# The short-convolution mixer reordered: next tile's first block before the output projection, and norm sums by additions on GpSimd and VectorE

**Profile.** One profiled execution on the slowest core, in us unless ns is written; L12 is line 12 of the kernel. 1 busy time (PEld: TensorE's weight loads), 2 busy tenths in 40 slices (PEclk: granted clock), 3 DMA queues, 4 the chain that ended last, 5 costly groups with the idle time before them and its releaser, 6 DMA issues.

```text
span 3118.2 us, 54435 instructions; the slowest of 8 cores (3114.3 to 3118.2 us)
## 1 busy us (share of the span) xinstructions
PE 3055.5 (98%) x18808; PEld 1689.6 (54%) x18808; DVE 1877.4 (60%) x2902; ACT 1187.4 (38%) x1824; POOL 529.0 (17%) x726
## 2 busy tenths in 40 slices
PE   6999999999999999999999999998999999999998
PEld 2454444555455545555777777664555545554556
DVE  3666666662486258614466665667775587548744
ACT  2343333440344044402455454556442354224421
POOL 0000000000000000002666666673000000000000
PEclk9999999999999999999999999999999999999999
DMA  9343131554256435543101010141635566444523
GB/s 195 112 115 115 61 133 50 104 128 100 51 129 173 89 56 135 150 110 113 22 17 30 15 31 14 23 116 35 130 76 132 117 98 154 132 109 88 149 71 73
DMA packets 68168, 292.32 MB, mean 94 GB/s; under 512 B 10304, under 2 KB 43968, under 8 KB 48704
## 3 DMA queue, kind: packets, MB, share of 16 engines
q0 software_dynamic: 16224, 124.26, 22.6%
q1 hardware_dynamic: 49968, 147.35, 14.8%
q10 hardware_dynamic: 1712, 17.23, 1.4%
HBM read 329.93 MB, written 81.58 MB: 132 GB/s over the span
## 4 chain that ended last, share of the span: by engine, by line
PE 94%; DVE 2%; ACT 1%; issue 1%; DMA 1%; POOL 0%; another core or an unknown queue 0%; DVEq 0%; ACTq 0%; SPq 0%; POOLq 0%
PE bank L922 19%; PE bank L930 19%; PE bank L952 16%; PE bank L836 11%; PE bank L1131 10%; PE bank L1138 5%; PE bank L850 4%; PE bank L1007 3%; PE bank L1163 2%; PE bank L1189 2%; PE bank L1078 1%; DMA vecs_sb<-vecs 1%; PE bank L812 0%; PE bank L797 0%; DVE C_hn L1707 0%
## 5 line engine op out<-in xcount | busy, mean ns | idle before, releaser
L922 PE MATMUL bank<-F_xn,F_w 128*128 128x458 bf16 (+2 forms) x3168 | 677.2, 357 | 5.5 <-DVE F_t L1749 3.7
L930 PE MATMUL bank<-F_xn,F_w 128*128 128x456 bf16 (+2 forms) x3168 | 676.1, 357 | 0.0
L952 PE MATMUL bank<-F_a,F_wd 128*128 128x456 bf16 (+2 forms) x2640 | 512.3, 355 | 0.0
L922 PEld LDWEIGHTS bank<-F_xn,F_w 128*128 128x128 bf16 x3168 | 309.1, 98 | 311.1 <-issue 14.2
L930 PEld LDWEIGHTS bank<-F_xn,F_w 128*128 128x128 bf16 x3168 | 310.0, 98 | 301.4
L1396 ACT ACTIVATE F_t<-F_t 128x456 f32<-128x456 f32 x378 | 220.2, 582 | 597.3 <-DVE F_t L1749 597.1
L952 PEld LDWEIGHTS bank<-F_a,F_wd 128*128 128x128 bf16 x2640 | 257.2, 97 | 250.3
L1788 DVE TENSOR_TENSOR F_a<-bank,F_t 128x456 bf16<-128x456 f32 x378 | 238.7, 631 | 224.4 <-ACT F_t L1396 222.0
L1131 PE MATMUL bank<-C_hn,C_w 128*128 128x512 bf16 x1536 | 360.7, 379 | 2.3 <-DVE C_kt L1932 2.3
L836 PE MATMUL bank<-A_xn,A_wci 128*128 128x458 bf16 (+2 forms) x1728 | 343.6, 358 | 3.5 <-DVE A_xn L1637 3.0
L445 POOL DMA_DIRECT2D F_w<-ffn_up x66 | 35.0, 531 | 1633.9 <-PE bank L930 1440.5
(11 more groups left out here) (143 smaller groups left out, 2615.6 us busy)
## 6 DMA issues: line engine op xcount, KB each, us to landing
F_w<-ffn_up POOLq DMA_DIRECT2D x66, 1024.0 KB, 9.2
F_wd<-ffn_down POOLq DMA_DIRECT2D x24, 1408.0 KB, 11.8
F_x<-x_d SPq DMA_DIRECT2D x15, 1832.0 KB, 8.0
x_d<-A_x ACTq DMA_DIRECT2D x9, 1832.0 KB, 5.8
x_d<-F_x SPq DMA_DIRECT2D x9, 1832.0 KB, 9.6
A_x<-x_tiles SPq DMA_DIRECT2D x8, 1832.0 KB, 11.3
x_d<-D_xs SPq DMA_DIRECT2D x6, 1832.0 KB, 6.7
C_w<-attn_qkv POOLq DMA_DIRECT2D x12, 768.0 KB, 7.8
```

Of the source, the lines that this page charges most:

```text
L922: mm = e.matmul(bank[cu % 2][:, 0:n + 2], lhsT=w[:, c, q * 128:(q + 1) * 128], rhs=b["xn"][:, c, m0:m0 + n + 2], start=(c == 0), stop=(c = ...
L930: mm = e.matmul(bank[UB[cu % 3]][:, 0:n], lhsT=w[:, c, (2 + q) * 128:(3 + q) * 128], rhs=b["xn"][:, c, 1 + m0:1 + m0 + n], start=(c == 0), ...
L952: mm = e.matmul(bank[DB[u % 3]][:, 0:n], lhsT=b["wd"][wn % 2][:, c, q * 128:(q + 1) * 128], rhs=b["a"][:, c, m0:m0 + n], start=(c == 0), s ...
```

**Timings so far.**

| | before |
|---|---|
| median time | 3124.78 us |
| runs | 3122.94 to 3707.27 us (3 runs) |
| profiled execution, its own time | 3120.02 us |
| span of the profiled core | 3118.2 us |
| spans of the 8 cores | 3114.3 to 3118.2 us |
| PE, DVE, ACT, POOL busy | 98%, 60%, 38%, 17% of the span |
| PE on the chain that ended last | 94% of the span |

**Task.**

```python
def rmsnorm(x, w):
    xf = x.astype(jnp.float32)
    y = xf * lax.rsqrt(jnp.mean(xf * xf, axis=-1, keepdims=True) + EPS)
    return (y * w.astype(jnp.float32)).astype(x.dtype)

def short_conv_mixer(xn, w_in, conv_w, w_out):
    b_g, c_g, h = jnp.split(xn @ w_in, 3, axis=-1)
    return (b_g * dwconv3(c_g * h, conv_w)) @ w_out
...
    for i in range(DEPTH):                      # DEPTH = 2
        h = rmsnorm(x, norm_w[i, 0])
        if i % N_MIXERS == 0:
            x = x + short_conv_mixer(h, conv_in[j], conv_w[j], conv_out[j])
        else:
            x = x + dilated_attention(h, attn_qkv[j], attn_out[j], rel_bias)
        h = rmsnorm(x, norm_w[i, 1])
        x = x + conv_ffn(h, ffn_up[i], ffn_conv_w[i], ffn_conv_b[i], ffn_down[i])
    return rmsnorm(x, final_norm)
```

**Patch.**

- Order on TensorE: block 0 of tile i + 1 now comes ahead of the output projection of tile i; blocks 1 to 7 follow it. VectorE and ScalarE are reordered to match: the next tile's normalized input is written between the gates of blocks 5 to 7, and the residual additions stand behind block 0 of the next tile.
- First norm: for tiles 2 to 8, GpSimd adds the 8 chunks of squares (7 additions, `sum_sq`), and one matmul with ones sums the partitions, ahead of group (5, 2).
- Second norm: for all tiles but the last, VectorE adds the 8 chunks (7 additions, `dve_A_sum`, three behind block 2 and four behind block 3), and one matmul follows, ahead of group (4, 1).
- `A_h` has two buffers, `A_y` a spare chunk for block 0 of odd tiles; buffers move in memory to make room.

```diff
-        A_h = at(149984, "A_h", [128, KC, AW], BF16)
-        A_y = at(157312, "A_y", [128, KC, AW], BF16)
...
+        A_h = [at(149248, "A_h0", [128, KC, AW], BF16), at(221920, "A_h1", [128, KC, AW], BF16)]
+        A_y = at(156576, "A_y", [128, KC + 1, AW - 2], BF16)
...
+        def a_hi(i):
+            return 0 if i == NA - 1 else (i + 1) % 2
+
         def a_hn(i):
-            return packed(A_h, a_sz[i])
+            return packed(A_h[a_hi(i)], a_sz[i])
+
+        def wait_h_out(e, i):
+            e.wait_ge(a_ho[a_hi(i)], 16 * sum(a_hi(j) == a_hi(i) for j in range(i + 1)))
+
+        def a_y(ti, c):
+            return A_y[:, KC if c == 0 and ti % 2 else c, 0:a_sz[ti]]
...
+            def sum_sq(i):
+                W = a_sz[i] + 2
+                e.wait_ge(a_sq, i + 2)
+                e.wait_ge(a_xn, 8 * i)
+                for k in range(7):
+                    if k:
+                        e.wait_ge(a_cs, 7 * (i - 2) + k)
+                    e.tensor_tensor(out=A_sq[:, 0, 0:W] if k == 6 else A_rstd[:, 0:W], in0=A_rstd[:, 0:W] if k else A_sq[:, 0, 0:W],
+                                    in1=A_sq[:, k + 1, 0:W], op=ALU.add).then_inc(a_cs, 1)
+
+            for i in range(2, 5):
+                sum_sq(i)
             e.wait_ge(c_ebo, 16)
             f_load_w(e, 0, 0)
             f_load_w(e, 0, 1)
+            for i in range(5, NA):
+                sum_sq(i)
             pool_F0(e)
...
             e.wait_ge(a_ln, min(i + 2, NA))
-            if i == NA - 1:
+            if i >= NA - 2:
                 e.wait_ge(a_ln2, i)
+            if i < NA - 1:
+                e.wait_ge(a_ch, 7 * (i + 1))
+                e.matmul(bank[7][:, 0:a_sz[i]], lhsT=ones[:, :], rhs=a_hn(i)[:, 0, :], start=True, stop=True).then_inc(a_st2, 1)
+                return
             for c in range(KC):
                 mm = e.matmul(bank[7][:, 0:a_sz[i]], lhsT=ones[:, :], rhs=a_hn(i)[:, c, :], start=(c == 0), stop=(c == KC - 1))
             mm.then_inc(a_st2, 1)
...
                     e.wait_ge(a_ln2, i - 1)
+                    e.wait_ge(a_cs, 7 * (i - 1))
+                    e.matmul(bank[7][:, 0:a_sz[i] + 2], lhsT=ones[:, :], rhs=A_sq[:, 0, 0:a_sz[i] + 2], start=True, stop=True).then_inc(a_st, 1)
+                    return
                 for c in range(KC):
...
-            stats(0)
-            for ti in range(NA):
-                T = a_sz[ti]
-                W = T + 2
-                for q in range(24):
-                    if ti and q == 9:
+            def project(ti, k):
+                W = a_sz[ti] + 2
+                if ti == 0 and k in (0, 1, 2, 4, 6):
+                    e.wait_ge(a_wci[(0, 1, 2, 2, 3, 3, 4, 4)[k]], 16)
+                for j in range(3):
+                    if ti and (k, j) == (4, 1):
                         pe_A_stats2(e, ti - 1)
-                    u = 24 * ti + q
-                    k, j = q // 3, q % 3
-                    if ti == 0 and j == 0 and k in (0, 1, 2, 4, 6):
-                        e.wait_ge(a_wci[(0, 1, 2, 2, 3, 3, 4, 4)[k]], 16)
+                    if ti + 1 < NA and (k, j) == ((5, 2) if ti else (6, 0)):
+                        stats(ti + 1)
+                    u = 24 * ti + 3 * k + j
                     if u >= 5:
                         proj_bank_free(u - 5)
                     for c in range(KC):
-                        if q == 0:
+                        if k == 0 and j == 0:
                             e.wait_ge(a_xn, 8 * ti + c + 1)
                         mm = e.matmul(bank[u % 5][:, 0:W], lhsT=A_wci[:, k, c, j * 128:(j + 1) * 128], rhs=A_xn[ti % 2][:, c, 0:W],
                                       start=(c == 0), stop=(c == KC - 1))
                     mm.then_inc(a_pj, 1)
-                if ti + 1 < NA:
-                    stats(ti + 1)
+
+            def output(ti):
...
+            stats(0)
+            for ti in range(NA):
+                project(ti, 0)
+                if ti:
+                    output(ti - 1)
+                for k in range(1, KC):
+                    project(ti, k)
+            output(NA - 1)
...
-            if i:
-                e.wait_ge(a_ho, 16 * i)
+            if i >= 2:
+                wait_h_out(e, i - 1 if i == NA - 1 else i - 2)
             e.activation(out=a_hn(i), in_=A_x[i % 3][:, :, 1:a_sz[i] + 1], func=AF.Square).then_inc(a_sq2, 1)
...
                     copy_c(k)
+                    if ti and k == 4:
+                        act_A_fin2(e, ti - 1)
                     tap(k)
                     if ti == 2:
                         if k == 0:
                             e.wait_ge(c_bias, 16)
                         e.activation(out=A_eb[:, 3 * k:3 * k + 3, :], in_=A_bias[:, 3 * k:3 * k + 3, :], func=AF.Exp).then_inc(c_eb, 1)
                     if ti and k == 0:
+                        store(ti - 1)
+                    if ti and k == 1:
                         act_A_sq2(e, ti - 1)
-                    if ti and k == 2:
-                        act_A_fin2(e, ti - 1)
-                    if k == 3 and ti + 1 < NA:
+                    if k == (2 if ti else 3) and ti + 1 < NA:
                         sq(ti + 1)
-                if ti + 1 < NA:
-                    fin(ti + 1)
+                    if k == 5 and ti + 1 < NA:
+                        fin(ti + 1)
+            wait_h_out(e, NA - 3)
             store(NA - 1)
...
+        def dve_A_sum(e, i, k):
+
+            h = a_hn(i)
+            T = a_sz[i]
+            if k == 0:
+                e.wait_ge(a_sq2, i + 1)
+            else:
+                e.wait_ge(a_ch, 7 * i + k)
+            e.tensor_tensor(out=h[:, 0, :] if k == 6 else A_rstd2[:, 0:T], in0=h[:, 0, :] if k == 0 else A_rstd2[:, 0:T],
+                            in1=h[:, k + 1, :], op=ALU.add).then_inc(a_ch, 1)
...
-                    if k == 0 and ti:
+                    if k == 0 and ti >= 2:
+                        e.wait_ge(a_op, 8 * (ti - 1))
+                    if k == 1 and ti:
                         e.wait_ge(a_op, 8 * ti)
                     e.wait_ge(a_pj, 3 * n + 3)
                     e.wait_ge(a_t2, n + 1)
-                    e.tensor_tensor(out=A_y[:, k, 0:T], in0=bank[(3 * n + 2) % 5][:, 1:T + 1], in1=t[:, 0:T], op=ALU.mult).then_inc(a_yd, 1)
-                for k in range(KC):
+                    e.tensor_tensor(out=a_y(ti, k), in0=bank[(3 * n + 2) % 5][:, 1:T + 1], in1=t[:, 0:T], op=ALU.mult).then_inc(a_yd, 1)
+                second = ti >= 2
+                nxt = ti + 1 < NA
+                gate(0)
+                if second:
+                    dve_A_norm2(e, ti - 2, (4,))
+                conv(0)
+                if ti:
+                    for oc in range(KC):
+                        add(ti - 1, oc)
+                        if second and oc < 3:
+                            dve_A_norm2(e, ti - 2, (5 + oc,))
+                if ti == 4:
+
+                    e.wait_ge(c_ebo, 16)
+                    e.memset(FB[0]["xn"][:, :, 0:1], 0.0).then_inc(FB[0]["s_halo"], 1)
+                if ti == 5:
+                    e.wait_ge(a_end, 1)
+                    e.tensor_copy(out=FB[0]["xn"][:, :, m_sz[0] + 1:m_sz[0] + 2], in_=A_ends[:, :, 0:1]).then_inc(FB[0]["s_halo"], 1)
+                gate(1)
+                conv(1)
+                for k, cs in ((2, range(0, 3)), (3, range(3, 7))):
                     gate(k)
-
-                    if ti and 3 <= k < 7:
-                        dve_A_norm2(e, ti - 1, (2 * k - 6,))
                     conv(k)
-                    if ti and 3 <= k < 7:
-                        dve_A_norm2(e, ti - 1, (2 * k - 5,))
-                for oc in range(KC):
-                    if ti + 1 < NA:
-                        apply(ti + 1, oc)
-                    e.wait_ge(a_op, 8 * ti + oc + 1)
-                    e.tensor_tensor(out=xw[:, oc, 1:T + 1], in0=bank[5 + (8 * ti + oc) % 2][:, 0:T], in1=xw[:, oc, 1:T + 1],
-                                    op=ALU.add).then_inc(a_rd, 1)
+                    if ti:
+                        for c in cs:
+                            dve_A_sum(e, ti - 1, c)
+                gate(4)
+                conv(4)
+                if ti:
+                    dve_A_norm2(e, ti - 1, (0, 1))
+                gate(5)
+                if ti:
+                    dve_A_norm2(e, ti - 1, (2,))
+                conv(5)
+                if ti:
+                    dve_A_norm2(e, ti - 1, (3,))
+                if nxt:
+                    apply(ti + 1, 0)
+                    apply(ti + 1, 1)
+                gate(6)
+                if nxt:
+                    apply(ti + 1, 2)
+                else:
+                    dve_A_norm2(e, ti - 1, (4,))
+                conv(6)
+                if nxt:
+                    apply(ti + 1, 3)
+                    apply(ti + 1, 4)
+                gate(7)
+                if nxt:
+                    for c in (5, 6, 7):
+                        apply(ti + 1, c)
+                else:
+                    dve_A_norm2(e, ti - 1, (5, 6, 7))
```

(44 more changed lines are left out.)

**Estimate beforehand.** TensorE was taken to bound the first mixer. Eight tiles lose 6.7 and save 2.7 us (32 in all), last product 2 later, minus 5 at the weights, minus a few for slack: +25, 3148 us, range 3106 to 3176.

**Outcome.** Change in run time: +2.1%.

The changed kernel takes 3188.4 us (median of 4 runs, 3187.25 to 3190.07) against 3124.66 us for the kernel before: ratio 1.0206, 95% interval 1.0186 to 1.0226, 63.7 us more. All of it arises in the first mixer: the feed-forward layer's first matmul starts at 507.8 to 510.9 us on the eight cores before and at 572.1 to 576.8 us after, 65 us later by the medians. One note on what follows: in some executions, of the kernel before too, some pairs of cores ran long stretches at a granted clock of 0.81, so the experiments are read by the cores at full clock.

What follows compares the result with a forecast made beforehand.

Steps and rivals of the forecast that it cites:

- eight tiles at 2.7 us: First mixer, TensorE: each of eight tiles saves 2.7 us; 105 of 144 statistics matmuls dropped, 20 us.
- The wait, forecast at 5.7 us a tile: Before group (4, 1), TensorE asks for VectorE's sum near 15.5 us, it ends at 21.1: stands about 5.7 us.
- VectorE's pace: Second norm's chain on VectorE: dependent operations start 0.80 us apart; an addition takes 627 ns, about 0.73 us in a chain.
- The clock: Behind the new waits: if they slow TensorE as after 66.80 us, up to 3 us a tile more.
- Minus a few where slack absorbs it.: Last term of the sum, first mixer: slack absorbs a few us of the added time, leaving +25 us.
- 1 us a tile for normalized input that comes late: VectorE, with seven more operations in the projections, delivers the next tile's last normalized chunk about 1 us late.
- The moved block, forecast at 5 us: Input projection block (24 matmuls, 4.65 us) moves into tile 0's 6.33 us wait for output weights, worth about 5 us.

**Why the prediction was wrong.**

The forecast was 3148 us, 25 us more, from a new wait of TensorE; the change cost 63.7 us. The direction and the mechanism were right, the range (to 3176 us) was too low, and two terms of the sum were mis-sized or left out. Two slips of reading weigh little: a full tile of the kernel before takes 53.0 and not 52.7 us (nothing was added up from it), and 105 matmuls save 20.3 us, where eight tiles at 2.7 us make 21.6.

**The main cause.** In each of eight tiles VectorE sums the second norm's squares by seven chained additions, the last four behind block 3's product, and TensorE waits for that sum ahead of group (4, 1). In the changed kernel these waits are 64.6 us. With VectorE's additions alone taken out, and their sums made by matmuls again, the time was 3122.8 us, the loss gone. The spared matmuls, 105 of 0.19 us (20 us), are far less than the waits.

**The wait, forecast at 5.7 us a tile.** The steps forecast from the end of an output projection were: gate of block 2 at 8.65 us, its product at 12.3, three additions done at 14.5, block 3's product at 18.2, the sum at 21.1, TensorE at the wait from 15.5. Measured in the tile whose output projection is followed by the next matmul at 334.76 us: 8.7, 12.5, 15.1, 19.7, 23.8, and 15.7. The steps fit up to block 2's product; the third addition, which starts just after GpSimd does and takes 1.2 us, is the first that is late. Where GpSimd does not add, the forecast wait is the measured one: 5.5 us in tile 8 of the changed kernel, 5.4 to 5.7 us in seven of eight tiles with GpSimd's additions taken out (6.8 us in the other).

**The step that failed: VectorE's pace taken from rows in which GpSimd was idle.** The sum used 0.69 us for a tap and 0.73 us for a chained addition. While GpSimd adds, both of its inputs in SBUF, VectorE's operations with two SBUF inputs took 1.07 to 1.30 us, all but one in the tile read (0.69 us), and those with a PSUM input stayed at 0.63 us. That makes the waits 8.2 us and longer. With GpSimd's additions taken out, full-clock cores spanned 19 us less; with GpSimd adding for nobody, while TensorE summed by itself, they spanned 19 us more again. The Trainium skill's page "SBUF — State Buffer", section "Who interferes with whom", says that a VectorE instruction with two SBUF inputs contends with a GpSimd instruction that reads SBUF, and that one with at most one SBUF input, outside the 2-port performance modes, does not. By that rule the taps and additions had to slow down and the gates and products had not, and but for that one addition the traces agree: 1.29 against 0.63 us.

**The clock, named but left out of the sum.** It was forecast that a long wait might slow TensorE "up to 3 us a tile more", as the first output projection showed before (64 matmuls took 15.33 instead of 12.40 us behind a wait of 6.33 us for the weights), but the sum went without it. It belonged in it: behind each wait the granted clock stood at 0.50 (1.2 GHz) for some 3 to 6 us, 14 us of lost time over the eight waits of one core. With the waits filled by useless matmuls the time fell by 13.7 us, and a tile by 1.6 us. The Trainium skill's page "TensorE: Matmul & The Clock Gate", section "What's actually happening", describes an idle state of 1.2 GHz that activity releases; the 0.50 rows agree.

**"Minus a few where slack absorbs it."** No slack was found: the forecast's 1 us a tile for normalized input that comes late was there (three waits of 0.2 us and matmuls 0.6 us apart before block 0 of the next tile). With GpSimd's sums kept and VectorE's out, those waits came to 9.7 us, as much as the 9.5 us of matmuls that GpSimd spares.

**The moved block, forecast at 5 us.** The order alone gave 3119.1 us, 5 us under the kernel before by the medians, 1 us by cores of one chip, and its first mixer ended 1.7 us earlier. The gain at the weights was there, 6.4 us up to the output projection of tile 1; what the sum lacked is that the new order makes each later tile 0.5 us longer (53.4 against 52.9 us). What makes it so was not isolated.

**The account.** Over the forecast's +25 us: 19 us for GpSimd beside VectorE, 14 us for the clock, together 58 us of 63.7 us. The rest, 6 us, was not isolated; the 4 us deducted for slack and the 1.3 us by which the saving was counted too high are of its size.

**What to carry to other kernels.**

Work taken off a busy engine is a gain only if the new producer delivers before the place of use: here 20 us of matmuls were bought with 64.6 us of waits, and a look at when the last addition ends against when TensorE asks tells it beforehand. Price an addition on VectorE and one on GpSimd together, not each from rows where the other is idle, and prefer operations with a PSUM input where they must overlap. A wait of TensorE can cost more than itself: each of those here, 5.4 to 9.4 us long, was followed by a stretch at half clock, 1.6 us more a tile. Where such a wait can't be removed, filling it with matmuls can buy that back.

**What the runs showed of the hardware that was not expected.**

- Two streams of chained additions, one on GpSimd and one on VectorE, fall into step, 1.40 us from one start to the next on both (354.75 and 356.15 us on GpSimd, 355.20 and 356.60 us on VectorE): 1.25 us an operation on GpSimd (0.99 us for its quickest, 1.06 us for its first) and 1.24 to 1.30 us on VectorE, against 0.63 us for VectorE's alone. GpSimd slows by a quarter, VectorE to half its pace.
- Full-clock cores of the kernel with idle GpSimd additions and of the changed kernel agree (3182.4 to 3187.5 and 3181.0 to 3188.5 us) although one has 49 matmuls (9.5 us) more. Without them TensorE waited 4.9 us for normalized input, with them 0.6 us: work in front of a later wait was close to free. In the mixer alone the kernel with more matmuls was 2 to 4 us behind, read on two cores.
- The slow stretch behind a wait had no fixed length: on one core of the changed kernel it was 3 to 6 us behind eight waits of 5.5 to 9.4 us.
